# Prompt attention: one of three PSUM banks for the turned probabilities becomes a second value accumulator

## The chip, the cores and the metric

The kernel runs on one core of a Trainium2 chip. Its engines, as the profile names them: PE (TensorE, matmuls; PEld are its weight loads), DVE (VectorE), ACT (ScalarE), POOL (GpSimd) and SP (SyncE, which here only issues transfers). The metric is the device time of one execution in microseconds. Each engine works through its own list of instructions in order and waits on semaphores that the others raise.

## The reference, cut to what matters

The reference is one step of a hybrid layer (a recurrent mixer, a sparse attention, a feed-forward part with a convolution) for a prompt of 1024 tokens and for eight decoding sequences. The change touches the sparse attention of the prompt alone: 8 heads in 2 groups of 4 that share keys and values, head size 64, and three branches whose results are weighted by gates and added.

```python
o_cmp, p_cmp = cmp_attend(q, kc, vc, qpos)
...
o_slc = slc_attend(q, kv_all[:, :, 2], kv_all[:, :, 3], idx, sel_ok, qpos)
o_win = win_attend(q, win_all[:, :, 0], win_all[:, :, 1], qpos, win_kpos)
g = jax.nn.sigmoid(gate_raw.astype(jnp.float32)).reshape(B, T, 3, NSA_KV_HEADS, NSA_GROUP)[..., None]
o = g[:, :, 0] * o_cmp + g[:, :, 1] * o_slc + g[:, :, 2] * o_win
```

Each branch is a masked softmax of scaled scores times values. For a prompt of this length the selected branch takes in all past blocks, so it is causal attention; the window branch sees the last 512 keys; the compressed branch has 63 keys.

## The kernel before, in words

The kernel is a chain of stages, each a block in which all five engines run and at whose end they meet. `prompt_attention` is the stage in question. `project_out` follows it.

**Units.** The work is cut into units: for each of the two head groups one unit of the compressed branch (CMP), which computes the scores of all eight query tiles of 128 rows, and then for each query tile `qt` a unit of the selected branch (SLC) and one of the window branch (WND). Of a unit of SLC or WND the scores of 4 heads over `qt + 1` key blocks (at most 5 for WND) are computed.

**Front half of a unit.** PE computes scores into two PSUM tensors of two banks each (`ps`), filled in turn; one filling is a fill of 1, 2 or 4 heads (L866, L868, L870, L871, for CMP L855 and L858). DVE takes the maximum (L781; L768 to L770 for CMP), ACT the exponential (L694, L686), which releases the fill; DVE turns the sums into coefficients (L794, L795), and POOL scales the probabilities by them (L651).

**Back half of a unit**, three units later (`AHEAD = 3`). For each key block, called a group and numbered `G` through the whole stage (140 of them), PE transposes the probabilities of the four heads, four transposes of 128 x 128 into one bank of `pt` (`turn`, L890). `pt` has three banks, taken in turn (`G % 3`). ACT copies the bank, rounded, to `PTH` (`high_of`, L708, or L704 for the compressed probabilities), and DVE writes what the rounding left to `PTL` (`rest_of`, L803). PE multiplies both by the values and adds into one bank `acc` (`values`, L910 and L911, or L906, L907, L914, L915): one accumulation goes over the SLC and the WND unit of a query tile and the compressed probabilities of that tile. `PTH` and `PTL` have three places in SBUF, and the change leaves them at three.

**Order on PE.** The order is written out by `merged`: turns of unit `i` are interleaved with fills of unit `i + 3`. `values(G - 2)` is called right after `turn(G)`. Ahead of `turn(G)` PE waits for the rest of group `G - 3` (L803), ahead of `values(G)` for the rest of group `G`, and ahead of the first `values` of a query tile for the evacuation of the accumulator by both `half` (ACT, L715) and `lower` (DVE, L808) of the tile before.

**Order on ACT and DVE.** They follow the same list. The evacuation of a tile's accumulator comes after the second group of the next tile: on DVE the rest of that group, the copy `lower`, then two additions of `lower` and `half` into `oT` (L815), which SP writes out.

**Set-up.** Before all this, PE transposes the keys of the second head group in four sets of four transposes (L844) into the banks of `pt` in turn; ACT (L670) and DVE (L745) split each set into two parts. Only the fourth set waits, for the first L745.

**PSUM.** Two tensors of two banks for scores, three banks `pt`, one bank `acc`: all eight.

Of the kernel before, what the change touches and what calls it, by code (L numbers as in the profile page):

```python
# [5 lines left out]
F32 = mybir.dt.float32  # L6
# [7 lines left out]
P = 128  # L14
# [20 lines left out]
SCALE = DK ** -0.5  # L35
# [466 lines left out]
def prompt_attention(nc, io, keep, scratch, consts_sb):  # L502
# [56 lines left out]
    with ExitStack() as ctx:  # L559
# [18 lines left out]
        lower = sb("lower", [64, 512])  # L578
        oT = [sb(f"oT{i}", [P, 2, P]) for i in range(2)]
        ps = [ctx.enter_context(nc.psum_tensor(f"s{i}", [P, T], F32)) for i in range(2)]  # L580
        pt = [ctx.enter_context(nc.psum_tensor(f"pt{i}", [P, 4, P], F32)) for i in range(3)]
        acc = ctx.enter_context(nc.psum_tensor("acc", [P, 512], F32))

        q_in = [sem("q_in0"), sem("q_in1")]
        kT_ready, kH_ready, kL_ready = sem("kT_ready"), sem("kH_ready"), sem("kL_ready")
# [81 lines left out]
        def _(act):  # L667
            for e in range(4):
                act.wait_ge(kT_ready, e + 1)
                nc.scalar.mul(KT[1][:, 0, e // 2, 512 * (e % 2):512 * (e % 2) + 512], pt[e % 3][:].rearrange("p b c -> p (b c)"), SCALE  # L670
                              ).then_inc(kH_ready, 1)

            def second_high(i):
# [23 lines left out]
            def high_of(u, k):  # L697
                G = u.group0 + k
                act.wait_ge(t_ready, G + 1)
                src = pt[G % 3][:].rearrange("p b c -> p (b c)")  # L700
                if u.pair and k == u.groups - 1:
                    if u.qt + u.g > 0:
                        act.wait_ge(pv_ready, pv_before[u.n - 2 if u.qt else u.n - 3])
                    nc.scalar.copy(PcH[:], src).then_inc(h_ready, 1)  # L704
                else:
                    if G >= 3:
                        act.wait_ge(pv_ready, pv_of_group[G - 3])
                    nc.scalar.copy(PTH[:, G % 3, :], src).then_inc(h_ready, 1)  # L708

            def upper_half(u):  # L710
                a = u.g * NQ + u.qt
                act.wait_ge(pv_ready, pv_before[u.n])
                if a >= 1:
                    act.wait_ge(oT_ready, 2 * a)
                nc.scalar.copy(half[:], acc[64:128, :]).then_inc(half_ready, 1)  # L715

            late = None
            for i in range(-AHEAD, NU + 1):
# [22 lines left out]
        def _(dve):  # L741
            for e in range(4):
                dve.wait_ge(kH_ready, e + 1)
                at = (slice(None), e // 2, slice(512 * (e % 2), 512 * (e % 2) + 512))
                nc.vector.scalar_tensor_tensor(KT[1][:, 1][at], pt[e % 3][:].rearrange("p b c -> p (b c)"), SCALE, KT[1][:, 0][at].bitcast(F32),  # L745
                                               ALU.mult, ALU.subtract).then_inc(kL_ready, 1)

            def second_low(i):
# [49 lines left out]
            def rest_of(u, k):  # L798
                G = u.group0 + k
                dve.wait_ge(h_ready, G + 1)  # L800
                src = pt[G % 3][:].rearrange("p b c -> p (b c)")
                hi, lo = (PcH[:], PcL[:]) if u.pair and k == u.groups - 1 else (PTH[:, G % 3, :], PTL[:, G % 3, :])
                nc.vector.tensor_tensor(lo, src, hi.bitcast(F32), ALU.subtract).then_inc(l_ready, 1)  # L803

            def both_halves(u):
                a = u.g * NQ + u.qt
                dve.wait_ge(pv_ready, pv_before[u.n])
                nc.vector.tensor_copy(lower[:], acc[0:64, :]).then_inc(lower_ready, 1)  # L808
                dve.wait_ge(half_ready, a + 1)
                dve.wait_ge(lower_ready, a + 1)  # L810
                if a >= 2:
                    dve.wait_ge(oT_out[a % 2], 16 * (a // 2))
                for odd in range(2):
                    at = lambda x: x.rearrange("p (k o c) -> p k o c", k=2, o=2)[:, :, odd]
                    nc.vector.tensor_tensor(oT[a % 2][64 * odd:64 * odd + 64], at(lower[:]), at(half[:]), ALU.add).then_inc(oT_ready, 1)  # L815
# [21 lines left out]
        @block.tensor  # L837
        def _(pe):
            for e in range(4):
                if e == 3:  # L840
                    pe.wait_ge(kL_ready, 1)
                for b in range(4):
                    keys = kk[:, e // 2, 4 * (e % 2) + b].rearrange("p d x -> p (d x)")
                    last = nc.tensor.transpose(pt[e % 3][:, b, :], keys, ident[:])  # L844
                last.then_inc(kT_ready, 1)

            def scores(u, b):
# [25 lines left out]

            def turn(u, k):
                G = u.group0 + k
                if G >= 3:
                    pe.wait_ge(l_ready, G - 2)
                elif G == 0:
                    pe.wait_ge(kL_ready, 4)
                pair = u.pair and k == u.groups - 1  # L880
                for h in range(R):
# [4 lines left out]
                    else:  # L886
                        if k == 0:
                            pe.wait_ge(p_ready, R * u.dense + h + 1)
                        src = Pr_of(u)[:, h, P * k:P * k + P]
                    last = nc.tensor.transpose(pt[G % 3][:, h, :], src, ident[:])  # L890
                last.then_inc(t_ready, 1)

            def values(u, k):
                G = u.group0 + k
                a = u.g * NQ + u.qt
                out = acc[:]
                pe.wait_ge(l_ready, G + 1)
                if u.kind == SLC and k == 0:
                    if a == NQ:
                        pe.wait_ge(vL_ready, 2)  # L900
                    if a >= 1:
                        pe.wait_ge(half_ready, a)
                        pe.wait_ge(lower_ready, a)
                done = u.kind == WND and k == u.groups - 1
                if u.pair and done:
                    nc.tensor.matmul(out, VC[:, 0, u.g, :], PcH[:], start=False, stop=False)  # L906
# [2155 lines left out]
```

## Time and profile before

| | us |
|---|---|
| median of 3 runs | 2410.34 |
| lowest, highest | 2406.26, 2414.07 |
| the profiled execution | 2406.49 |
| its span, first to last instruction | 2404.7 |
| set-up of the stage (1165 to 1200) | 35.0 |
| main part of the stage (1200 to 1471) | 271.0 |

All rows are from the one profiled execution; times in them are microseconds from the start of its span. Over the whole span PE is busy 2256.3 us (94%), DVE 1307.0 (54%), ACT 945.3 (39%) and POOL 513.0 (21%). The chain of work that ended last lies in the feed-forward stage at the end and says nothing of this stage, so the stage has to be read from its own table of busy time, its waits and its timeline. The mean granted clock of PE is 0.967 of full speed over the span.

### The profile page before, as it was taken

What the parts mean: (1) busy time and instruction counts of PE and PEld (TensorE: products, weight loads), DVE (VectorE), ACT (ScalarE), POOL (GpSimd) and SP (SyncE); (2) the same over time, 40 slices, a digit from 0 to 9 for tenths busy, and PEclk for the clock granted to TensorE, in tenths of its full rate; (3) what the DMA queues carried; (4) which work ended last, traced back from release to release, by engine and by line L of the source; (5) the groups of instructions that cost most, each with busy time, mean ns of one, the idle gap of its engine ahead of it and who ended that gap; (6) DMA issues with size and microseconds to landing.
All of it is one profiled execution on the core that took longest, in us unless ns stands there. A gap on an engine that the chain in (4) does not pass through costs nothing. (4 is left out here: it accounts for less than half of the span.)

```text
span 2404.7 us, 39963 instructions
## 1 busy us (share of the span) xinstructions
PE 2256.3 (94%) x15806; PEld 2032.7 (85%) x15806; DVE 1307.0 (54%) x2975; ACT 945.3 (39%) x1910; POOL 513.0 (21%) x874
## 2 busy tenths in 40 slices
PE   6999999999999999869889898989999999999998
PEld 5999987877778777648767676869999999999998
DVE  5124137767767768743487786543333334355556
ACT  4114124555545544422275675212222222144444
POOL 0001004333324332200187683100000000011110
PEclk9999999999999999879699999989999999999999
DMA  4215726645446544297120112311111111122223
GB/s 122 68 53 188 279 100 214 219 161 182 167 151 217 172 155 133 52 284 229 36 62 5 44 43 72 109 52 49 44 44 52 44 44 44 52 84 80 81 72 119
DMA packets 213557, 263.10 MB, mean 109 GB/s; under 512 B 32658, under 2 KB 180370, under 8 KB 204018
## 3 DMA queue, kind: packets, MB, share of 16 engines
q1 hardware_dynamic: 195240, 159.71, 22.0%
q0 software_dynamic: 18160, 101.27, 12.1%
q8 instruction: 102, 1.67, 0.3%
q14 instruction: 55, 0.45, 0.1%
HBM read 202.76 MB, written 65.05 MB: 111 GB/s over the span
## 5 line engine op out<-in xcount | busy, mean ns | idle before, releaser
L1549 PE MATMUL f<-hH,wH 128*128 128x352 f32 x1056 | 341.4, 323 | 5.2 <-DVE wL L1422 5.2
L1549 PE MATMUL f<-hL,wH 128*128 128x352 f32 x1056 | 339.1, 321 | 0.0
L1549 PE MATMUL f<-hH,wL 128*128 128x352 f32 x1056 | 338.7, 321 | 0.0
L2527 ACT CAST a_XTH<-cpt 64x256 fp32r<-64x256 f32 (+1 forms) x576 | 200.9, 349 | 146.4 <-PE cpt L2734 135.8
L2643 DVE TENSOR_TENSOR a_XTL<-cpt,a_XTH 64x256 fp32r<-64x256 f32 (+1 forms) x576 | 230.3, 400 | 29.8 <-ACT a_XTH L2527 21.5
L1564 PE MATMUL f<-wdH,aH 128*128 128x256 f32 (+1 forms) x792 | 222.1, 285 | 8.7 <-DVE aL L1475 4.8
L1564 PE MATMUL f<-wdL,aH 128*128 128x256 f32 (+1 forms) x792 | 220.1, 284 | 0.0
L2749 PE MATMUL cph<-a_XTH,w1H 128*128 128x512 f32 x512 | 216.4, 423 | 0.0
L2749 PE MATMUL cph<-a_XTH,w1L 128*128 128x512 f32 x512 | 204.1, 399 | 0.0
L2749 PE MATMUL cph<-a_XTL,w1H 128*128 128x512 f32 x512 | 204.1, 399 | 0.0
L1549 PEld LDWEIGHTS f<-hH,wH 128*128 128x128 f32 x1056 | 198.6, 188 | 5.3 <-DVE wL L1422 5.3
L1564 PE MATMUL f<-wdH,aL 128*128 128x256 f32 x704 | 200.3, 285 | 0.0
L1549 PEld LDWEIGHTS f<-hL,wH 128*128 128x128 f32 x1056 | 198.9, 188 | 0.0
L1549 PEld LDWEIGHTS f<-hH,wL 128*128 128x128 f32 x1056 | 198.5, 188 | 0.0
L1422 DVE TENSOR_TENSOR wL<-raw,wH 128x1024 fp32r<-128x1024 f32 x44 | 53.8, 1225 | 225.1 <-ACT wH L1325 222.6
L1475 DVE TENSOR_TENSOR aL<-a_aT,aH 128x1408 fp32r<-128x1408 f32 x64 | 104.0, 1624 | 103.8 <-ACT aH L1363 103.5
L1564 PEld LDWEIGHTS f<-wdH,aH 128*128 128x128 f32 (+1 forms) x792 | 148.2, 187 | 11.0 <-DVE aL L1475 5.5
L1363 ACT CAST aH<-a_aT 128x1408 fp32r<-128x1408 f32 (+1 forms) x72 | 91.4, 1269 | 147.3 <-PE f L1564 147.3
L1564 PEld LDWEIGHTS f<-wdL,aH 128*128 128x128 f32 (+1 forms) x792 | 145.9, 184 | 0.0
L1564 PEld LDWEIGHTS f<-wdH,aL 128*128 128x128 f32 x704 | 136.3, 194 | 0.0
L486 PE MATMUL pj<-wH,xL 128*128 128x256 f32 (+2 forms) x464 | 130.9, 282 | 0.0
L486 PE MATMUL pj<-wH,xH 128*128 128x256 f32 (+2 forms) x464 | 130.8, 282 | 0.0
(486 smaller groups left out, 5358.4 us busy)
## 6 DMA issues: line engine op xcount, KB each, us to landing
raw<-in_w_in POOLq DMA_DIRECT2D x12, 1024.0 KB, 6.1
a_V<-v_s SPq DMA_DIRECT2D x6, 2048.0 KB, 12.1
v_s<-X SPq DMA_DIRECT2D x22, 512.0 KB, 6.2
raw<-in_w_gate SPq DMA_DIRECT2D x22, 512.0 KB, 3.9
raw<-in_w_val SPq DMA_DIRECT2D x22, 512.0 KB, 3.9
wraw<-in_w_down SPq DMA_DIRECT2D x44, 256.0 KB, 4.0
z_tok<-stage SPq DMA_DIRECT2D x48, 128.0 KB, 5.0
a_akq<-hq SPq DMA_DIRECT2D x32, 192.0 KB, 5.3
```

The costliest lines, as they stand in the source:

```text
L486: last = nc.tensor.matmul(bank[u % 8][0:r, 0:nw], xp[:, k, a * P:a * P + r], wp[:, j % 2, k, 0:nw], **flags)
L1363: nc.scalar.copy(aH[:, h, :, 0:r], aT[:, NFH * h:NFH * h + NFH, t * P:t * P + r]).then_inc(aH_ready, 1)
L1422: nc.vector.tensor_tensor(wL[:, a], raw[:, a], wH[:, a].bitcast(F32), ALU.subtract).then_inc(wL_ready, 1)
L1475: nc.vector.tensor_tensor(dst, aT[:, NFH * h:NFH * h + NFH, t * P:t * P + r], aH[:, h, :, 0:r].bitcast(F32), ALU.subtract).then_inc(aL_rea ...
L1549: last = nc.tensor.matmul(bank[3 * a + n][:, 0:w], wp[:, a, k, :], hp[:, k, c0:c0 + w], start=(k + part == 0), stop=(k == KD - 1 and part ...
L1564: last = nc.tensor.matmul(bank[t % 3][0:rows, 0:QW], ap[:, h, j, 0:rows], wp[:, f, :], start=first, stop=final)
L2527: nc.scalar.copy(turned(XTH, u, s, k, g, a), split(bank(at, k)[:], u, k, g, a)).then_inc(h_ready, 1)
L2643: last = nc.vector.tensor_tensor(turned(XTL, u, s, k, g, a), split(bank(at, k)[:], u, k, g, a), hi.bitcast(F32), ALU.subtract)
L2749: last = nc.tensor.matmul(out[:, :, 0:n], w[:, s, k, q, m * P:(m + 1) * P], x[:, s % 2, k, :, q:q + n], **flags)
```

## The change

It makes `pt` two banks and `acc` two banks, taken in turn by query tile (`a % 2`, `a` counts the tiles of both head groups). The waits follow: `turn(G)` waits for the rest of group `G - 2`; the first `values` of a tile waits for the evacuation of the tile before the last one; of the four sets of key transposes the third and the fourth wait, for the first and second L745. The number and form of all computing instructions stay, and so does their order on every engine.

```diff
-        pt = [ctx.enter_context(nc.psum_tensor(f"pt{i}", [P, 4, P], F32)) for i in range(3)]
-        acc = ctx.enter_context(nc.psum_tensor("acc", [P, 512], F32))
+        pt = [ctx.enter_context(nc.psum_tensor(f"pt{i}", [P, 4, P], F32)) for i in range(2)]
+        acc = [ctx.enter_context(nc.psum_tensor(f"acc{i}", [P, 512], F32)) for i in range(2)]
...
-                src = pt[G % 3][:].rearrange("p b c -> p (b c)")
+                src = pt[G % 2][:].rearrange("p b c -> p (b c)")
...
-                nc.scalar.copy(half[:], acc[64:128, :]).then_inc(half_ready, 1)
+                nc.scalar.copy(half[:], acc[a % 2][64:128, :]).then_inc(half_ready, 1)
...
-                nc.vector.tensor_copy(lower[:], acc[0:64, :]).then_inc(lower_ready, 1)
+                nc.vector.tensor_copy(lower[:], acc[a % 2][0:64, :]).then_inc(lower_ready, 1)
...
-                if e == 3:
-                    pe.wait_ge(kL_ready, 1)
+                if e >= 2:
+                    pe.wait_ge(kL_ready, e - 1)
...
-                if G >= 3:
-                    pe.wait_ge(l_ready, G - 2)
+                if G >= 2:
+                    pe.wait_ge(l_ready, G - 1)
...
-                    last = nc.tensor.transpose(pt[G % 3][:, h, :], src, ident[:])
+                    last = nc.tensor.transpose(pt[G % 2][:, h, :], src, ident[:])
...
-                out = acc[:]
+                out = acc[a % 2][:]
                 pe.wait_ge(l_ready, G + 1)
                 if u.kind == SLC and k == 0:
                     if a == NQ:
                         pe.wait_ge(vL_ready, 2)
-                    if a >= 1:
-                        pe.wait_ge(half_ready, a)
-                        pe.wait_ge(lower_ready, a)
+                    if a >= 2:
+                        pe.wait_ge(half_ready, a - 1)
+                        pe.wait_ge(lower_ready, a - 1)
```

## Rows read from the trace of the kernel before

**Rows 1.** Busy time by stretch: PE, PEld, DVE, ACT, POOL, granted clock, DMA.
```profile
1165.00:1200.00 35.00, 30.79 (x135) 29.13 (x135) 17.75 (x22) 8.67 (x27) 5.95 (x5) 0.50 0.12 31
1200.00:1471.00 271.00, 236.00 (x1417) 198.27 (x1417) 220.29 (x347) 181.38 (x400) 205.58 (x126) 0.97 0.11 35
...
1330.70:1334.10 3.40, 2.90 (x11) 1.90 (x10) 3.23 (x5) 1.17 (x2) 0.65 (x1) 0.50 0.14 41
```
**Rows 2.** Waits of PE, 1198 to 1472 (total, times, longest), then those of `acc`.
```profile
PE acc L910 <- DVE a_lower L808: 11.1, 12, 3.5
PE s L866 <- ACT a_Prw L694: 9.6, 7, 3.4
PE s L866 <- ACT a_Prs L694: 8.0, 6, 2.8
...
  DVE a_PTL L803: 25.7, 35
```
**Rows 3.** Timeline of the set-up (start, duration, engine, line; idle before in brackets).
```profile
1167.98 3.65 PE L844 MATMUL pt<-ident,kk 128*128 128x128 f32 x16 [9.00 <-PEq L1582]
...
1169.73 0.69 DVE L745 SCALAR_TENSOR_TENSOR a_KTb<-pt,a_KTb 128x512 fp32r<-128x512 f32 x1 [8.76 <-ACT a_KTb L670]
...
1171.28 0.78 PE L855 MATMUL s<-cmask,eye 128*128 128x512 f32 x1
...
1179.18 1.23 DVE L768 TENSOR_REDUCE a_nmc<-s 128x16 f32<-128x1024 f32 x1 [6.20 <-PE s L858]
```
**Rows 4.** Timeline at the boundary before tile 5, DVE and then PE.
```profile
1277.02 0.67 DVE L808 COPY a_lower<-acc 64x512 f32<-64x512 f32 x1
1277.78 1.66 DVE L815 TENSOR_TENSOR a_oT<-a_lower,a_half 64x256 f32<-64x256 f32 x2
1279.48 0.82 DVE L781 TENSOR_REDUCE a_nm<-s 128x1 f32<-128x640 f32 x1
1280.22 0.68 DVE L803 TENSOR_TENSOR a_PTL<-pt,a_PTH 128x512 fp32r<-128x512 f32 x1
...
1277.84 0.47 PE L910 MATMUL acc<-a_PTH,V2a 128*128 128x512 f32 x1 [1.51 <-DVE a_lower L808]
...
1280.17 0.60 PE L890 MATMUL pt<-ident,a_Prs 128*128 128x128 f32 x4
1280.95 0.50 PE L910 MATMUL acc<-a_PTH,V2a 128*128 128x512 f32 x1 [0.19 <-DVE a_PTL L803]
```
**Rows 5.** Timeline, PE and DVE, around the compressed fills of the second head group.
```profile
1302.75 0.50 PE L910 MATMUL acc<-a_PTH,V2a 128*128 128x512 f32 x1 [0.36 <-DVE a_PTL L803]
...
1309.27 1.23 DVE L768 TENSOR_REDUCE a_nmc<-s 128x16 f32<-128x1024 f32 x1 [2.40 <-PE s L858]
...
1312.90 0.50 PE L910 MATMUL acc<-a_PTH,V2a 128*128 128x512 f32 x1 [1.36 <-DVE a_PTL L803]
...
1318.05 1.23 DVE L768 TENSOR_REDUCE a_nmc<-s 128x16 f32<-128x1024 f32 x1 [3.20 <-PE s L858]
...
1321.75 0.50 PE L910 MATMUL acc<-a_PTH,V2a 128*128 128x512 f32 x1 [0.25 <-DVE a_PTL L803]
```
**Rows 6.** Timeline at the boundary before tile 7, PE and DVE.
```profile
1329.58 0.47 PE L910 MATMUL acc<-a_PTH,V2a 128*128 128x512 f32 x1 [3.55 <-DVE a_lower L808]
...
1329.52 2.10 DVE L815 TENSOR_TENSOR a_oT<-a_lower,a_half 64x256 f32<-64x256 f32 x1
```
**Rows 7.** Timeline near the end of the stage, PE and DVE.
```profile
1463.63 0.60 PE L890 MATMUL pt<-ident,a_Prw 128*128 128x128 f32 x4
1463.98 0.47 PE L910 MATMUL acc<-a_PTH,a_V2b 128*128 128x512 f32 x1
...
1465.44 0.60 PE L890 MATMUL pt<-ident,a_Prw 128*128 128x128 f32 x4
...
1464.88 0.69 DVE L803 TENSOR_TENSOR a_PTL<-pt,a_PTH 128x512 fp32r<-128x512 f32 x1 [0.21 <-ACT a_PTH L708]
```
**Rows 8.** Timeline of PE in the stretch after rows 4.
```profile
1291.08 0.50 PE L866 MATMUL s<-KTa,Qa 128*128 128x512 f32 x1 [0.86 <-ACT a_Prs L694]
```

More of the change, by code:

```diff
@@ L669, in _ @@
                 act.wait_ge(kT_ready, e + 1)
-                nc.scalar.mul(KT[1][:, 0, e // 2, 512 * (e % 2):512 * (e % 2) + 512], pt[e % 3][:].rearrange("p b c -> p (b c)"), SCALE
+                nc.scalar.mul(KT[1][:, 0, e // 2, 512 * (e % 2):512 * (e % 2) + 512], pt[e % 2][:].rearrange("p b c -> p (b c)"), SCALE
                               ).then_inc(kH_ready, 1)
@@ L744, in _ @@
                 at = (slice(None), e // 2, slice(512 * (e % 2), 512 * (e % 2) + 512))
-                nc.vector.scalar_tensor_tensor(KT[1][:, 1][at], pt[e % 3][:].rearrange("p b c -> p (b c)"), SCALE, KT[1][:, 0][at].bitcast(F32),
+                nc.vector.scalar_tensor_tensor(KT[1][:, 1][at], pt[e % 2][:].rearrange("p b c -> p (b c)"), SCALE, KT[1][:, 0][at].bitcast(F32),
                                                ALU.mult, ALU.subtract).then_inc(kL_ready, 1)
@@ L800, in rest_of @@
                 dve.wait_ge(h_ready, G + 1)
-                src = pt[G % 3][:].rearrange("p b c -> p (b c)")
+                src = pt[G % 2][:].rearrange("p b c -> p (b c)")
                 hi, lo = (PcH[:], PcL[:]) if u.pair and k == u.groups - 1 else (PTH[:, G % 3, :], PTL[:, G % 3, :])
@@ L839, in _ @@
             for e in range(4):
-                if e == 3:
-                    pe.wait_ge(kL_ready, 1)
+                if e >= 2:
+                    pe.wait_ge(kL_ready, e - 1)
                 for b in range(4):
                     keys = kk[:, e // 2, 4 * (e % 2) + b].rearrange("p d x -> p (d x)")
-                    last = nc.tensor.transpose(pt[e % 3][:, b, :], keys, ident[:])
+                    last = nc.tensor.transpose(pt[e % 2][:, b, :], keys, ident[:])
                 last.then_inc(kT_ready, 1)
```

## Prediction

> **What bounds the kernel now.** I read the stage table first: the change touches one stage, prompt attention, which has a set-up of 35 us at half clock and a main part of 271 us in which TensorE (PE) is busy 236.0 us and VectorE (DVE) 220.3 us [rows 1]. Neither has much room, so I next asked what each of PE's waits there is for. The matmuls into `acc` wait 11.1 us in 12 places for the copy `lower`, and in 35 places, 25.7 us (matmuls and weight loads together), for the `PTL` rest of their own group; the score fills wait 17.6 us for exponentials [rows 2]. The first of these is what the second accumulator takes away; the second is what losing a bank of `pt` can make worse. Then I followed the timeline of all engines through each boundary between two query tiles and through each stretch with a wait for `PTL`, asking who is late next.
>
> I call the four transposes of a group T (L890), its two copies H (ScalarE, L708) and L (DVE, L803), its two matmuls into the accumulator V (L910, L911), and the score matmuls F. PE's order is T(n), V(n-2), often F, T(n+1), V(n-1).
>
> **Part 1, the accumulator: a wait of 11.1 us goes, but DVE is late behind it.** The boundary before tile 5 is the pattern. V waits 1.51 us until `lower` is copied at 1277.69 (1277.02 + 0.67) [rows 4]. But DVE itself runs on without a gap: two additions into `oT` to 1279.44, a maximum at 1279.48, and then the L at 1280.22, which ends at 1280.90 [rows 4]. PE's V after the next F and the next two T waits for just that L, and starts at 1280.95 [rows 4]. If V goes 1.5 us earlier at the boundary, PE arrives earlier and stands before the same L. The whole 1.51 us is given back. In the next stretch a fill waits 0.86 us for an exponential [rows 8], whose maximum hangs on DVE, so PE's lateness or earliness is wiped out there once more. The same holds at the tile-7 boundary: the wait is 3.55 us, but the next L can't begin before the `oT` additions are done, the first of which takes 2.10 us from 1329.52 [rows 6]. The early boundaries are followed by fill waits of the kind of rows 2. Where neither holds (tiles 3 and 4), waits of 0.2 to 0.5 us may survive in part. Bounds: 0 to 11.1 us of gain; I take 0.2 us, since each boundary I followed has DVE without a gap behind it.
>
> **Part 2, two banks for `pt`.** T(n) now waits for L(n-2), not L(n-3). V(n-2), right behind T(n), waits for L(n-2) in both kernels. So the wait is not longer, but it stands one T earlier: T used to be done under it and now follows it. T before its V costs 0.35 us (1463.63 to 1463.98) [rows 7]. Queued behind the wait on PE are this V and the next F, and behind T hang H and L. If every one of the 35 waits paid it, that would be 12.3 us; where a DVE wait or an exponential wait follows, it is hidden. At 1280.17, for instance, T would start at 1280.95 and V at 1281.3, 0.35 us late, and the fill wait of 0.86 us takes it up [rows 4, 8]. I find it uncovered in two places.
>
> First, the end of the first half. V waits 0.36 us at 1302.75; behind it come the long compressed-score fills, and DVE waits 2.40 us for PE. V waits 1.36 us at 1312.90, with another such fill behind it, for which DVE waits 3.20 us. V waits 0.25 us at 1321.75 [rows 5]. With DVE waiting for PE, nothing hides the three blocks: 3 x 0.35 = 1.05 us. For the two-bank rounds after the next boundary, where groups again follow each other without fills, I add 0.25 us, a round and a half of the 0.18 us worked out next. Sum 1.3 us.
>
> Second, the stretch at the very end, which has no fills. In it a group takes PE 0.905 us (T at 1463.63 and, two groups on, at 1465.44). The L of the T at 1463.63 ends at 1465.57 (1464.88 + 0.69), so T to end of L is 1.94 us [rows 7]. T two groups on is at 1465.44, 0.13 us before that. It would now start 0.05 us behind it (that is the lag of V behind L at 1280.90 in rows 4), at 1465.62: 0.18 us for each two groups, or 0.995 us a group instead of 0.905. This stretch holds the last 18 groups or so, with the last boundary in its midst. Up to that boundary I count 0.35 us for a wait at the head of the stretch and two pairs of groups of 0.18 = 0.7 us, by which L, and so `lower` behind it on DVE, comes later; then 0.15 us for the first T behind the boundary, and four pairs of 0.18 = 0.7 us to the end. Sum 1.6 us (rounded up). The last V ends the stage, so this has no cover.
>
> **Part 3, the set-up.** The third of the four sets of key transposes now waits for the first L745. The 16 transposes run from 1167.98 to 1171.28, 0.206 us each, so the third set started at 1169.63; the first L745 ends at 1170.42 (1169.73 + 0.69) [rows 3]. The third set starts 0.8 us later; the fourth waits for the second L745, done by then. PE's fills follow at once, and DVE waits 6.20 us for the second one [rows 3], so no other work hides it: 0.8 us. Its bounds are 0 (if the exponentials later in the set-up take it up) and 0.85.
>
> **The sum**, against the profiled execution (2406.49 us, span 2404.7 and 1.8 around it): 0.8 + 1.3 + 1.6 - 0.2 = +3.5 us, 2410.0. The median of the runs shown lies 3.85 us above that execution, so I forecast 2410.34 + 3.5 = 2413.8 us. A measurement of this kernel can tell about 0.3%, 7.2 us, from no change (2403.1 to 2417.6); this is within it.
>
> **Rivals.** (a) *The boundary waits pay in full.* If DVE's order is looser than the timeline makes it look, PE gets its 11.1 us: 2410.3 - 11.1 + 3.7 = 2402.9 us, faster. For it: the waits are PE's longest named ones in the stage, and PE is the busiest engine. Against it: the DVE rows behind each boundary are without gaps. This is also where a rule of the Trainium skill bears, Perfetto Trace Analysis, section "Matmuls": independent matmul groups should rotate through different PSUM banks, so that the evacuation of one overlaps the matmuls of the next. By that rule the time would come out as in this rival. The same rule speaks against the change for `pt`, whose groups rotate through fewer banks.
>
> (b) *Each wait costs its block.* PE pays 0.35 us at each of the 35 waits for `PTL`, because every two-bank round closes a loop of T, H and L of 1.99 us (1.94 + 0.05). It decides from the point where PE needs less than 2 us for two groups. Then 12.3 + 0.8 = 13.1 us: 2423.4 us, slower. For it: the end stretch does run at 1.81 us for two groups. Against it: with a fill between them two groups take longer than the loop, 3.1 us from the V at 1277.84 to the V at 1280.95 [rows 4], and 17.6 us of fill waits can take a late T up.
>
> (c) *The change moves nothing that counts.* Parts 2 and 3 are hidden after all, in the 35 us in which PE is idle in the main part (271.0 - 236.0) [rows 1], and part 1 gives nothing either: 2410.3 us, give or take 1. Against it: at the very end PE has no idle time to hide them in.
>
> (d) *The clock.* At 1330.7 the granted clock is 0.5 for 3.4 us, right behind the wait of 3.55 us [rows 1, 6]. With the change that wait is cut short or split by T waiting for L, and other idle times shift. One such stretch more or less is at most 1.7 us either way; it widens the range, and is no case of its own.
>
> **Chances.** The forecast 0.65 (2411 to 2417), (c) 0.12, (a) or a good part of it 0.08, (b) or a good part of it 0.15. Of the forecast's own share a little lies past 2417.6. So faster by over 0.3% is 0.07, within 0.3% 0.78, slower 0.15. For 8 in 10 the range takes in (c) with the spread of the runs below it (2406.26 to 2414.07 before, about 4 us each way) and half of (b): 2406 to 2420 us.
>
> **What would show it.** In the profile after: no wait of V for `lower`, or nearly none, but a wait of T (L890) for `PTL` of about the size that V had, and V without one. In the end stretch T at a distance of 1.99 us for two groups instead of 1.81. The first L768 of the set-up about 0.8 us later. DVE's busy time the same, and its waits for PE at the compressed fills longer. If the stage's main part, 271 us before, is 268 us or less, part 1 was wrong: DVE did not hold PE. If it is over 280 us, there are loops with a fill in them that close on the second bank, and part 2 was too small.

## The result and the profile after

The changed kernel takes 2419.54 us, the median of 6 runs (2416.99 to 2420.56), against 2409.79 us for the kernel before on the same chip (6 runs, 2406.26 to 2414.07). The ratio is 1.0037, 95% interval 1.0025 to 1.005: 9.75 us slower, by a little over the 0.3% that can be told from no change. I had forecast 3.5 us more and gave most of the chance to "within 0.3%". The time lies inside the range, near its upper end, but outside the 2411 to 2417 us that I had called the forecast.

The profiled execution took 2420.56 us (span 2418.8). The stage views follow: the set-up, the main part and one half-clock stretch, which answer to [rows 1], with the same columns.

```profile
1173.25:1208.25 35.00, 30.36 (x134) 28.77 (x134) 16.95 (x22) 7.84 (x24) 5.12 (x4) 0.50 0.12 31
1209.25:1485.10 275.85, 235.95 (x1417) 195.75 (x1417) 220.22 (x347) 181.71 (x399) 205.08 (x125) 0.97 0.11 35
1343.40:1346.80 3.40, 3.40 (x14) 2.80 (x13) 1.35 (x3) 1.18 (x2) 0.00 (x0) 0.50 0.10 28
```

In the main part PE and DVE are busy as long as before, to 0.1 us (236.0 and 220.3 there), and the part takes 4.9 us more. So the loss is all in waiting. The waits of PE between 1206 and 1487 (in all, times, longest) answer to [rows 2]. The first line is one of before that belongs to them, the waits of PE's matmuls alone for the rest of their own group:

```profile
PE acc L910 <- DVE a_PTL L803: 5.4, 14, 1.4
```
```profile
PE pt L890 <- DVE a_PTL L803: 17.6, 14, 2.5
PE s L866 <- ACT a_Prw L694: 13.4, 8, 3.4
PE s L866 <- ACT a_Prs L694: 7.4, 7, 3.0
PE acc L910 <- DVE a_PTL L803: 0.6, 2, 0.4
```

The wait for `lower` (11.1 us) is gone, as the change means it to be. A wait of T for L of 17.6 us stands there instead, and the fills wait 20.8 us for exponentials where they waited 17.6. The waits for DVE came to 11.1 + 5.4 = 16.5 us before and come to 17.6 + 0.6 = 18.2 now; with the 3.2 us more of the fills this is the 4.9 us. The boundary before tile 5 [rows 4] shows where the 1.51 us went. Timeline, DVE and then PE:

```profile
1286.25 0.67 DVE L808 COPY a_lower<-acc 64x512 f32<-64x512 f32 x1
1287.01 1.66 DVE L815 TENSOR_TENSOR a_oT<-a_lower,a_half 64x256 f32<-64x256 f32 x2
1288.70 0.82 DVE L781 TENSOR_REDUCE a_nm<-s 128x1 f32<-128x640 f32 x1
1289.44 0.68 DVE L803 TENSOR_TENSOR a_PTL<-pt,a_PTH 128x512 fp32r<-128x512 f32 x1
...
1285.59 0.48 PE L910 MATMUL acc<-a_PTH,V2a 128*128 128x512 f32 x1
1290.18 0.66 PE L890 MATMUL pt<-ident,a_Prs 128*128 128x128 f32 x4 [2.09 <-DVE a_PTL L803]
1290.59 0.47 PE L910 MATMUL acc<-a_PTH,V2a 128*128 128x512 f32 x1
```

V goes at 1285.59 without a wait, even before the copy of the finished accumulator begins. DVE runs the same four operations without a gap, and PE waits 2.09 us for the last of them, where it had waited 1.51 + 0.19 us before. V is 0.41 us behind its T now; it stood alone behind the wait in rows 4.

In the set-up, the third set of key transposes waits 0.56 us and the fourth follows it without a wait (PE and DVE rows, answering to [rows 3]):

```profile
1176.23 1.94 PE L844 MATMUL pt<-ident,kk 128*128 128x128 f32 x8 [8.99 <-PEq L1582]
...
1178.73 1.97 PE L844 MATMUL pt<-ident,kk 128*128 128x128 f32 x8 [0.56 <-DVE a_KTb L745]
...
1188.26 1.23 DVE L768 TENSOR_REDUCE a_nmc<-s 128x16 f32<-128x1024 f32 x1 [6.20 <-PE s L858]
```

From the first transpose to this L768 are 12.03 us, and 11.20 before (1167.98 to 1179.18): 0.83 us more.

To compare executions I set the start of the first key transpose (of its weight load, 0.03 us ahead of the matmul) to zero and read where the L of chosen groups begins (0 to 69 are the first head group, 70 to 139 the second). "Stage" runs from this zero to the end of the last `oT` addition. All are read from the timelines.

| kernel | L of group 0 | 45 | 69 | 115 | 139 | 0 to 139 | stage |
|---|---|---|---|---|---|---|---|
| before | 33.28 | 128.72 | 175.76 | 271.95 | 300.56 | 267.28 | 304.19 |
| changed | 34.08 | 129.67 | 179.61 | 275.74 | 306.42 | 272.34 | 310.06 |

The stage is 5.87 us longer: 0.80 in the set-up, 0.15 up to group 45, 2.90 from there to the end of the first head group, nothing beyond 0.1 from 70 to 115, and 2.07 in the last 24 groups. How much of this is the change's and how much the clock's is taken up behind the experiments. The spans of the two profiled executions differ by 14.1 us; 8.25 us of that lie ahead of the stage, where both kernels have the same instructions in the same order. Over the 14 profiled executions (of 13 kernels, the changed one twice) the stage began between 1167.95 and 1178.05, on average at 1172.7 for those with three banks of `pt` and at 1172.3 for those with two. So these 8.25 us are not the change's.

### The profile page after: what moved, and what is told of

The parts are those of the page before. It is cut to its first block and busy times, and to the rows that moved or that the text cites. A ratio compares the mean times of both kernels' runs of the same rounds, so it can differ in the third digit from the quotient of the medians.

```text
span 2418.8 us, 39963 instructions
## 1 busy us (share of the span) xinstructions
PE 2261.9 (94%) x15806; PEld 2032.5 (84%) x15806; DVE 1309.3 (54%) x2975; ACT 947.0 (39%) x1910; POOL 510.5 (21%) x874
```

## The experiments

Ratios are against the kernel before, measured on the same chip beside each.

**1. The early wait alone.** Three banks and one accumulator stay; T waits one group earlier, as if there were two banks.

```diff
-                if G >= 3:
-                    pe.wait_ge(l_ready, G - 2)
+                if G >= 2:
+                    pe.wait_ge(l_ready, G - 1)
```

> The kernel before with three banks and one accumulator, but the turn of group G waits for the rest of group G-2, as two banks would make it; the set-up is left as before. My theory (the early wait is the whole cost inside the main part, the second accumulator gives nothing): the main part grows by what the changed kernel's trace shows without its set-up, 5.86 - 0.80 = 5.1 us, and the time by about 5 us over before. Rival (the second accumulator does pay some us, which the early wait eats up in the changed kernel): this kernel has the early wait and the old accumulator wait both, so it is slower than before by clearly more than 5 us, up to 5 + 11 us, and waits for the lower half stay at 11 us in its profile.

Measured: 2414.02 us (12 runs) against 2411.67 (25 runs), ratio 1.0008 (0.9993 to 1.0022). PE's waits between 1200 and 1495:

```profile
PE pt L890 <- DVE a_PTL L803: 12.1, 13, 2.6
...
PE acc L910 <- DVE a_lower L808: 7.3, 12, 1.2
```

Groups 0 to 139 take 272.71 us, 5.4 more than before and 0.4 more than with the whole change. So the early wait makes the main part's loss in the trace by itself. The medians show less of it, 2.4 us (interval -2 to +5) where I had expected about 5. This kernel still waits 7.3 us for `lower`, and the changed kernel, which doesn't, is no more than 0.4 us faster over the same groups. The stage as a whole was only 2.3 us longer than before, because this execution's set-up was 3 us shorter (L of group 0 at 30.20); more on that below.

**2. The accumulator set free without a second bank.** The copies `half` and `lower` take constants from SBUF (`VC`) instead of `acc`, and V waits for neither. It leaves out the use of the accumulated values.

```diff
-                nc.vector.tensor_copy(lower[:], acc[0:64, :]).then_inc(lower_ready, 1)
+                nc.vector.tensor_tensor(lower[:], vc, vc, ALU.add).then_inc(lower_ready, 1)
...
-                    if a >= 1:
-                        pe.wait_ge(half_ready, a)
-                        pe.wait_ge(lower_ready, a)
```

> The kernel before with three banks, in which both evacuation copies read constant values from SBUF instead of the accumulator, and the first values of a tile wait for no evacuation. It leaves out the use of the value accumulator, so the attention output is not computed; the copies, additions and their order stay. It shows what a free second accumulator is worth without the loss of a bank. My theory: 0 to 0.5 us faster than before inside the stage, since DVE is late behind each boundary; no wait for the lower half is left, and the waits for PTL grow by about the same 11 us. Rival (the boundary waits pay in full): 11 us faster, 2399 us.

Measured: 2414.1 us (12 runs), ratio 1.0022 (1.0008 to 1.0037); groups 0 to 139 take 271.04 us, 3.8 more than before. The wait is gone, and V waits for L in its place:

```profile
PE acc L908 <- DVE a_PTL L803: 15.5, 15, 2.8
```

The experiment isn't clean: its substitute for `lower` cost DVE 14.2 us where the copy cost 10.8 (one took 3.13 us). That is 3.4 us (its additions took 1.0 us less), which may be most of what the kernel lost. What it says is that with three banks and no wait for the accumulator a gain of the size of the 11.1 us doesn't appear; one of a few us could hide behind the substitute's cost.

**3. The second accumulator undone**, in the changed kernel.

```diff
-        acc = [ctx.enter_context(nc.psum_tensor(f"acc{i}", [P, 512], F32)) for i in range(2)]
+        acc = ctx.enter_context(nc.psum_tensor("acc", [P, 512], F32))
...
-                    if a >= 2:
-                        pe.wait_ge(half_ready, a - 1)
-                        pe.wait_ge(lower_ready, a - 1)
+                    if a >= 1:
+                        pe.wait_ge(half_ready, a)
+                        pe.wait_ge(lower_ready, a)
```

> The changed kernel with its second accumulator undone: two banks of pt, one acc and its old waits, the eighth bank unused; the set-up waits as in the changed kernel. My theory (the second accumulator gives nothing and costs nothing): the main part of the stage, from the first to the last PTL rest, takes 272 to 274 us as in the two profiles of the changed kernel, and the median is within 2 us of the changed kernel's, so 7 to 10 us over before. Rival 1 (the second accumulator pays part of what the bank costs): slower than the changed kernel by 3 us or more. Rival 2 (the two accumulators themselves account for what the changed kernel, 9 to 10 us over before, lies above the kernel with the early wait and one accumulator, 2.4 us over before): 2 to 5 us over before.

Measured: 2417.6 us (12 runs) against 2408.12 (17 runs), ratio 1.0034 (1.0018 to 1.005). Groups 0 to 139 take 272.44 us and the stage 310.15, where the changed kernel has 272.34 and 310.06.

```profile
PE pt L890 <- DVE a_PTL L803: 10.4, 13, 1.9
...
PE acc L910 <- DVE a_lower L808: 7.3, 12, 1.2
```

10.4 + 7.3 = 17.7 us of waits, where the changed kernel has 17.6 + 0.6. Beside two banks of `pt`, the second accumulator moves 7.3 us of wait from V to T and is worth 0.1 us. The median is 9.5 us over before, as I had expected (7 to 10).

**4. The early wait at the end only** (groups from 116 on), a single execution.

```diff
-                if G >= 3:
+                if G >= 2 and G >= 116:
+                    pe.wait_ge(l_ready, G - 1)
+                elif G >= 3:
                     pe.wait_ge(l_ready, G - 2)
```

> The kernel before with the early wait (rest of group G-2 instead of G-3) for groups 116 and up alone, the stretch at the end of the stage. My theory: from group 115 to group 139 the stage grows by 2.1 us, as it did in the changed kernel, and nothing before that; two groups of the end stretch take 2.06 us instead of 1.81. Rival (the cost there came from what the early wait did to the order of things before): less than 1 us.

Measured: 2408.59 us. From group 115 to 139 it takes 30.67 us, 28.61 before: 2.06 us, against 2.07 in the changed kernel. T, on PE's timeline:

```profile
1464.91 0.66 PE L892 MATMUL pt<-ident,a_Prw 128*128 128x128 f32 x4
1465.86 0.66 PE L892 MATMUL pt<-ident,a_Prw 128*128 128x128 f32 x4
1466.97 0.66 PE L892 MATMUL pt<-ident,a_Prw 128*128 128x128 f32 x4
```

Two groups take 2.06 us (1464.91 to 1466.97), and 1.81 before. Up to group 115, where this kernel has the instructions and waits of the kernel before, it took 1.35 us less than that, which shows how far two executions of the same work differ.

**5. The early wait everywhere else** (not in groups 46 to 69, nor from 116 on), a single execution.

```diff
-                if G >= 3:
+                if G >= 2 and not 46 <= G < 70 and G < 116:
+                    pe.wait_ge(l_ready, G - 1)
+                elif G >= 3:
                     pe.wait_ge(l_ready, G - 2)
```

> The kernel before with the early wait for all groups but those of the two places where I hold that it costs (groups 46 to 69 and 116 up). My theory: it costs nothing there, 0 to 0.3 us between group 0 and 45 and between 70 and 115. Rival (it costs a block of 0.35 to 0.4 us at each wait for PTL, ten of which lie there): 3 us or more.

Measured: 2414.08 us. By its numbers my expectation of 0 to 0.3 us missed: from group 0 to 45 it took 1.60 us more than before, and from 70 to 115 0.61 us less. But the distance to the kernel before moves only at stretches in which one of the two has the clock at 1.2 GHz (up to group 9, from 54 to 64, and from 70 to 82); from group 13 to 48 it stays at one value to 0.01 us, and from 83 to 113 to 0.03. Where PE's V waited for its L before (1280.95 and 1424.19), V now comes 0.4 us late for six groups (35 to 40, 105 to 110), L doesn't move, and V is on time again behind them. With 4 this shows that outside the two places of the prediction the early wait costs nothing while the clock is whole. Its own time says nothing, since its stage began at 1178.05.

**6. The set-up's waits alone**, in the kernel before.

```diff
-                if e == 3:
-                    pe.wait_ge(kL_ready, 1)
+                if e >= 2:
+                    pe.wait_ge(kL_ready, e - 1)
```

> The kernel before with the set-up's waits of the changed kernel alone (third set of key transposes behind the first L745, fourth behind the second); nothing else is changed. Two measurements of the changed kernel were 9 to 10 us over before, while the traces put 5.9 us in the stage. Theory A (the set-up wait costs its 0.8 us, the rest is the spread of executions): 0 to 2 us over before. Theory B (the gap it puts into the set-up also keeps PE at the lower clock: of the traces so far the ones with a set-up wait of this kind all had the first maximum 12.06 us after the first key transpose, those without had 11.2 or 8.1 us): 3 to 5 us over before.

Measured: 2413.09 us (12 runs) against 2411.51 (17 runs), ratio 1.0006 (0.9991 to 1.0021). L of group 0 is at 34.08 (33.28 before), groups 0 to 139 take 266.80, and the stage 304.49. The set-up is 0.80 us longer in the trace; the times, 1.6 us more as in theory A, can't tell it from nothing.

**7. The changed kernel with its set-up free.** The four sets of key transposes use the two banks of `pt` and the two of `acc`, so none waits.

```diff
+        first = [x[:].rearrange("p b c -> p (b c)") for x in pt] + [x[:] for x in acc]
...
-                if e >= 2:
-                    pe.wait_ge(kL_ready, e - 1)
...
-                    last = nc.tensor.transpose(pt[e % 2][:, b, :], keys, ident[:])
+                    last = nc.tensor.transpose(first[e][:, P * b:P * b + P], keys, ident[:])
```

> The changed kernel with the four sets of key transposes in four banks (two of pt, two of acc), so that none of them waits; the main part is that of the changed kernel. Theory A: 0.8 us under the changed kernel, so 8 us over before by the medians so far. Theory B: 4 us under the changed kernel, about 5 us over before, and in the profile the first maximum 8.1 or 11.2 us after the first key transpose instead of 12.06.

Measured: 2420.51 us (6 runs), ratio 1.004 (1.0025 to 1.0055). Its profiled execution, 2413.71 us, is the shortest of the six; L of group 0 is at 30.15 there, groups 0 to 139 take 271.87 and the stage 305.64. The stage's execution is 4.4 us shorter than the changed kernel's, 3.9 of it ahead of group 0. The median didn't come down with the wait: 9.0 us over before (interval 6 to 13) fits the first theory's 8 and not the second's 5, though this execution's set-up is of the short kind that the second had named.

**8. The wait at the boundary made longer**, in the kernel before: the first V of a tile waits for the additions into `oT` too, not for the copy alone.

```diff
                         pe.wait_ge(lower_ready, a)
+                        pe.wait_ge(oT_ready, 2 * a)
```

> The kernel before, but the first values of a tile wait also for the two additions that follow the copy into lower on DVE, 0.9 to 1.7 us later at each of 15 boundaries (2.6 us at one). DVE, ACT and POOL do what they did. My theory (DVE holds the stage behind a boundary, and PE's wait there costs nothing): PE's wait at the boundaries grows from 11 to 25 us or more, and the stage grows by 0 to 2 us. Rival (a microsecond of PE's wait at a boundary is a microsecond of the stage, so that taking the wait away should have paid): the stage grows by 13 us or more.

Measured: 2421.18 us (7 runs) against 2409.42 (18 runs), ratio 1.0052 (1.0034 to 1.0071).

```profile
PE acc L911 <- DVE a_oT L815: 30.7, 14, 6.2
```

The wait is 30.7 us where it was 11.1, and groups 0 to 139 take 281.62 us, 14.3 more: 0.7 us for each microsecond of wait. I had held that PE has room there for a longer wait, since it has none to gain from a shorter one, and that was wrong. PE and DVE are close to each other at a boundary: whichever is made later is the one that counts. This execution also has more stretches at 1.2 GHz (eight between its set-up and its end, 37 us together, and the kernel before four with 14 us), so a part of the 14.3 us is the clock's. Not all of it: from group 13 to 48 it takes 5.0 us more, with one stretch of 3.4 us at 1.2 GHz where before had none, and that can't cost more than 1.7.

**9. A copy taken from DVE.** The additions into `oT` read the lower half in the accumulator and the copy `lower` goes; once in the changed kernel, once in the one before.

```diff
-                nc.vector.tensor_copy(lower[:], acc[a % 2][0:64, :]).then_inc(lower_ready, 1)
...
-                    nc.vector.tensor_tensor(oT[a % 2][64 * odd:64 * odd + 64], at(lower[:]), at(half[:]), ALU.add).then_inc(oT_ready, 1)
+                    nc.vector.tensor_tensor(oT[a % 2][64 * odd:64 * odd + 64], at(acc[a % 2][0:64, :]), at(half[:]), ALU.add).then_inc(oT_ready, 1)
...
-                        pe.wait_ge(lower_ready, a - 1)
+                        pe.wait_ge(oT_ready, 2 * (a - 1))
```

> The changed kernel (two banks, two accumulators) without the copy into lower: the two additions read the lower half straight from the accumulator. It takes 16 copies of 0.67 us = 10.8 us off DVE. If DVE holds the stage at the boundaries, as my theory says, the stage gets shorter by about 0.7 us at each boundary whose following stretch DVE holds, 5 to 10 us less than the changed kernel. Rival (PE's early wait and its loops hold the stage, and DVE doesn't): less than 2 us.

> The kernel before with the same edit: additions straight from the one accumulator, no copy into lower, and PE waits for the additions instead of the copy. DVE is relieved by the same 10.8 us, but PE is released after two additions (0.8 to 1.7 us, 2.5 at one tile) instead of a copy of 0.67 us. My theory: as DVE holds the boundaries and PE's release there doesn't matter, this gains nearly as much as the edit in the changed kernel, 5 to 9 us against before. Rival (PE's release at the boundaries matters): it gains less than 2 us, or loses.

Measured: from the changed kernel 2396.79 us (7 runs), ratio 0.9948 (0.9929 to 0.9967) against the kernel before; from the kernel before 2398.1 us (7 runs), ratio 0.9955 (0.9938 to 0.9971). The stage takes 294.19 and 294.79 us. Groups of DVE's instructions, the kernel before first, then the changed kernel without the copy (busy us, mean ns, idle before):

```profile
L815 DVE TENSOR_TENSOR a_oT<-a_lower,a_half 64x256 f32<-64x256 f32 x32 | 20.3, 634 | 2.0
L808 DVE COPY a_lower<-acc 64x512 f32<-64x512 f32 x16 | 10.8, 674 | 1.3 <-PE acc L915 1.3
```
```profile
L813 DVE TENSOR_TENSOR a_oT<-acc,a_half 64x256 f32<-64x256 f32 x32 | 13.3, 417 | 3.1 <-ACT a_half L715 2.0 <-issue 0.6
```

DVE has 10.8 + (20.3 - 13.3) = 17.8 us less to do, and groups 0 to 139 take 256.59 us, 15.8 less than in the changed kernel, where I had expected 5 to 10. DVE's work is what held the stage. In the kernel with one accumulator and three banks of `pt`, PE waits 14.6 us in 13 places for the additions, and its groups 0 to 139 take 258.01 us. This isn't a test of the accumulator's bank alone, since the two kernels differ in `pt` and the set-up too. Up to group 115, where the early wait costs least, the kernel with two accumulators is 2.6 us ahead (227.8 and 230.4), with more of its time at 1.2 GHz (20 us in the main part, and 14); at the end it loses 1.2. So with the copy gone the second accumulator seems to be worth 2 us or more, which the lost bank of `pt` eats up.

**10. All that helped together.** Experiment 9 in the changed kernel, the free set-up of 7, and from group 124 on, where no fill is left, transposes rotate through four banks, two of them in the score buffer, which stands idle by then. The cut shows how the bank is chosen; the copies and waits follow it.

```diff
+        def bank(G):
+            if G >= END and G % 4 >= 2:
+                return ps[0][:, 512 * (G % 2):512 * (G % 2) + 512]
+            return pt[G % 2][:].rearrange("p b c -> p (b c)")
...
```

> The kernel with additions straight from the two accumulators, and with both losses of the second bank mended where banks are idle: the four sets of key transposes of the set-up go to four banks (two of pt, two of acc) without a wait, and from group 124 on, where no score fills are left, the groups rotate through four banks, two of them from the idle score banks. My theory: 0.8 us back in the set-up and about 1.8 us back at the end, so the stage is 2.6 us shorter than with direct additions alone (294.2 to 291.6 us), and the end stretch runs at 0.905 us a group. Rival (at the end H and L hold PE, not the banks): the set-up gives 0.8 us and the end nothing.

Measured: 2395.54 us (6 runs) against 2409.42 (18 runs), ratio 0.9942 (0.9926 to 0.9958). It is 13.9 us faster than the kernel before and 23.0 us faster than the changed one, which ran beside it (experiment 11); from experiment 9 it can't be told apart by its time. From group 115 to 139 it takes 27.15 us where experiment 9 has 28.83, 1.7 us back of the 1.8 expected. Its stage took 285.7 us and not 291.6, 3.9 us of that because its set-up was a short one (L of group 0 at 30.15). T goes at steady distances of 0.90 us in either kind of bank:

```profile
1449.26 0.60 PE L902 MATMUL s<-ident,a_Prw 128*128 128x128 f32 x4
1450.16 0.60 PE L902 MATMUL pt<-ident,a_Prw 128*128 128x128 f32 x4
1451.06 0.60 PE L902 MATMUL pt<-ident,a_Prw 128*128 128x128 f32 x4
1451.96 0.60 PE L902 MATMUL s<-ident,a_Prw 128*128 128x128 f32 x4
```

**11. The changed kernel once more**, nothing altered, since the times had it 4 us slower than the trace explained.

> The changed kernel once more, beside the kernel before on this chip. In its first profile it was 14.1 us over the profile of before, of which 5.9 us in the stage and 8.2 us ahead of it, where the two kernels have the same instructions; the medians differed by 9.75 us. My theory (the part ahead of the stage varies by several us from execution to execution whatever the kernel, the stage costs 5.9 us): the medians now differ by 5 to 8 us. Rival (the change costs something ahead of the stage too): 9 to 10 us again, and the start of the key transposes again near 1176 us in the profile.

Measured: 2418.5 us (12 runs) against 2409.42 (18 runs), ratio 1.0038 (1.0026 to 1.005): 9.1 us, 6 to 12 by the interval. I had expected 5 to 8; the size came out as in the rival, but the start of the stage didn't. Its stage took 311.83 us, 7.6 more than before, and began at 1173.47.

## Why the prediction was right and wrong

**Part 1 (0.2 us of 11.1).** Right, as far as was measured. DVE stands behind each boundary wait; experiments 1 and 3 differ from the changed kernel by 0.4 and 0.1 us in the main part. Rival (a), that the waits pay in full, is out. With it goes the rule of the Trainium skill that I had named (Perfetto Trace Analysis, section "Matmuls") as a reason for a gain here: for `acc` the bank it asks for brought 0.1 us. In its other direction, for `pt`, the trace agrees with it: with fewer banks to rotate through, the main part took 5 us more. My reason went too far, though. Experiment 8 shows that PE has no room at a boundary for a later release, and I had read "DVE is busy" as if it had.

**Part 3 (0.8 us).** Right: 0.80 in the changed kernel and in experiment 6.

**Part 2, the end stretch (1.6 us).** The place and the mechanism were right, the size was 2.06 (experiment 4). The sum of the loop was T to end of L, 1.94, and 0.05. Here is that loop after, answering to [rows 7]:

```profile
1473.08 0.66 PE L890 MATMUL pt<-ident,a_Prs 128*128 128x128 f32 x4 [1.14 <-DVE a_PTL L803]
1473.49 0.47 PE L910 MATMUL acc<-a_PTH,a_V2b 128*128 128x512 f32 x1
1474.04 0.60 PE L890 MATMUL pt<-ident,a_Prs 128*128 128x128 f32 x4
1475.14 0.66 PE L890 MATMUL pt<-ident,a_Prs 128*128 128x128 f32 x4
...
1474.39 0.69 DVE L803 TENSOR_TENSOR a_PTL<-pt,a_PTH 128x512 fp32r<-128x512 f32 x1 [0.77 <-ACT a_PTH L708]
```

T at 1473.08 to T at 1475.14 is 2.06 us, for which I had 1.99. Four transposes behind a wait take 0.66 us, and 0.60 when PE comes to them without stopping (1474.04); so L ends 2.00 us behind the start of T and not 1.94. The loss for each two groups is 0.25 instead of 0.18. The distance to the kernel before grows by 0.39 at the head of the stretch (group 123), for which I had 0.35, and then in seven steps of 0.21 to 0.25. I had taken T's duration from rows in which it didn't wait, for a case in which it would.

**Part 2, the end of the first head group (1.3 us): 2.9 in the trace, 1.5 to 1.9 of it the change's.** Nine executions differ in nothing here but T's wait, the wait for `lower` and the places where PE's clock is at 1.2 GHz (granted 0.50). The third column gives the place of that stretch behind group 57, in us from the start of this group's L; some have another one ahead of it.

| execution | T waits for | 1.2 GHz behind 57 | groups 45 to 57 | 57 to 69 |
|---|---|---|---|---|
| before | L(n-3) | 3.1 to 6.5 | 30.89 | 16.15 |
| experiment 4 | L(n-3) | 1.9 to 5.3 | 31.86 | 15.60 |
| experiment 6 | L(n-3) | 0.6 to 7.4 | 30.27 | 16.64 |
| experiment 5 | L(n-3) | 3.4 to 10.2 | 30.11 | 17.90 |
| experiment 1 | L(n-2) | 2.8 to 9.6 | 31.58 | 18.38 |
| changed | L(n-2) | 5.6 to 9.0 | 31.96 | 17.97 |
| experiment 11 | L(n-2) | 6.0 to 9.4 | 31.58 | 17.98 |
| experiment 3 | L(n-2) | 2.1 to 5.5 | 31.96 | 16.75 |
| experiment 7 | L(n-2) | none | 31.57 | 16.63 |

The changed kernel and experiment 7 have the same instructions and waits here and differ by 1.34 us from group 57 to 69, with the stretch at 1.2 GHz and without it. Experiments 1 and 5 differ in the wait, while their stretches at 1.2 GHz lie alike: 1.47 us up to group 57 and 0.48 behind it. Of the 1.47, 0.40 is one short operation of DVE (L769) that took 0.57 us in one and 0.17 in the other; the rest, 1.07 us, is the three blocks behind the waits of [rows 5], for which I had 1.05. They show as DVE waiting longer for PE at the compressed fills, experiment 5 first, then experiment 1:

```profile
1317.88 1.23 DVE L768 TENSOR_REDUCE a_nmc<-s 128x16 f32<-128x1024 f32 x1 [2.38 <-PE s L858]
1326.23 1.23 DVE L768 TENSOR_REDUCE a_nmc<-s 128x16 f32<-128x1024 f32 x1 [2.77 <-PE s L858]
```
```profile
1314.22 1.23 DVE L768 TENSOR_REDUCE a_nmc<-s 128x16 f32<-128x1024 f32 x1 [2.77 <-PE s L858]
1322.96 1.23 DVE L768 TENSOR_REDUCE a_nmc<-s 128x16 f32<-128x1024 f32 x1 [3.11 <-PE s L858]
```

The 0.48 behind group 57, for which I had 0.25, isn't in the rounds at the boundary (0.08) but in one more such block, 0.40, at group 69. PE's V waits there too in the kernel before (0.58 and 0.47 us, at 1341.89 and 1344.46), and I had left these two waits out of my list.

At the boundary before tile 7 itself the trace shows where the third bank goes. DVE behind its two additions, in experiment 5 (old wait) and experiment 1 (early wait), both with the stretch at 1.2 GHz on it:

```profile
1339.94 1.89 DVE L803 TENSOR_TENSOR a_PTL<-pt,a_PTH 128x512 fp32r<-128x512 f32 x3
1343.42 0.69 DVE L803 TENSOR_TENSOR a_PTL<-pt,a_PTH 128x512 fp32r<-128x512 f32 x1 [1.59 <-ACT a_PTH L708]
```
```profile
1337.37 1.29 DVE L803 TENSOR_TENSOR a_PTL<-pt,a_PTH 128x512 fp32r<-128x512 f32 x2
1339.89 0.69 DVE L803 TENSOR_TENSOR a_PTL<-pt,a_PTH 128x512 fp32r<-128x512 f32 x1 [1.23 <-ACT a_PTH L708]
```

While DVE is held up by its copy and its additions, PE can put three groups into three banks, and only two into two. DVE then works off three L in one run, or two. This looks like a loss of an L's time, but DVE only waits earlier instead of longer: the sixth L begins 6.69 and 6.76 us behind the first. With the clock whole the difference is larger, up to 0.6 us (4.4 us in experiment 4, which has 0.7 us of its stretch there, and 5.0 in experiment 7). What does cost is the clock: while it is at 1.2 GHz four transposes take 1.05 us and not 0.60, just where T, H and L follow each other one at a time. In the changed kernel this lies at 1343.40 to 1346.80, the third of the windows above, 5.6 us behind the L of group 57, and before it lies 3.1 us behind [rows 1]. So rival (d), the clock, has a good part in the 2.9 us. The early wait is 1.5 us by experiments 1 and 5 (1.07 + 0.48), or 1.9 by the averages of the table (49.3 us from group 45 to 69 with it, 47.4 without). The other 1.0 to 1.4 us are how the two executions' stretches at 1.2 GHz happen to lie. No run shows that the change moves them.

**The trace's sum** is 0.80 + 0.15 + 2.90 + 2.07 = 5.9 us for the forecast's 3.5. Two terms of the forecast were too small, T behind a wait (0.5 us at the end) and the block left out at group 69 (0.2), and 1.0 to 1.4 us were the clock's; the gain of 0.2 us for part 1 didn't show, and 0.15 us came up to group 45. Rival (b), that each wait costs its block, is out: between groups 5 and 45, and from 70 to 115, the distance to the kernel before ends within 0.1 us of where it began, and experiment 5 shows the late V being made up. Its price was wrong as well. The 35 waits and 25.7 us of [rows 2] count matmuls and weight loads together; matmuls alone wait 14 times, 5.4 us, so (b) should have been 14 x 0.35 + 0.8 = 5.7 us and not 13.1. That 5.7 comes near the trace's 5.9 is chance, since only about five of the 14 waits cost their block. The upper end of my range, 2420 us, is half of the 13.1 above the forecast; with half of 5.7 it would have been near 2417. That the measured 2419.54 us lies inside the range is luck. The test that I had named (main part over 280 us or under 268) came out between the two, at 275.9.

**What stays open.** The medians put the change at 9.75, 9.1 (experiment 11) and, with one accumulator, 9.5 us, and the traces at 5.9, 7.6 and 6.0. So 2 to 4 us are not located. They are hardly the main part's: groups 0 to 139 took 271.9, 272.3 and 274.2 us in the three executions with the changed kernel's main part, and 266.8 and 267.3 in the two with that of before, on average 5.8 us more. The second accumulator isn't their cause (experiment 3). A candidate is the set-up's length, which the next section has: with the change's waits the set-up was never one of the short ones. That would be worth up to some 3 us in the median, but experiment 6 has 1.6 us for the set-up's waits (interval -2 to +5) and experiment 7 no gain without them. Both intervals are too wide to rule it in or out.

## What to carry to other kernels

Before a buffer is moved from one rotation to another, ask of each what its engine partner does when the wait ends: a wait with a busy engine behind it gave nothing back (11.1 us of waits here, 0.1 us of gain), though making it longer did cost. A wait that moves ahead of one more block costs that block wherever no other wait follows that takes it up, five times 0.3 to 0.4 us here, and a loop of producer and consumer pays in each round. List all the waits, by matmuls alone, before pricing some of them, and price a block that will stand behind a new wait by rows in which such a block does stand behind a wait. Before a difference of a us or two between two traces is explained, compare executions of the same instructions: here they differed by as much, by where the clock was low. And where two engines are close to each other, take work from the one that holds the stage: one copy less brought 13 to 15 us, where a bank brought none.

## What the runs showed of the hardware

**Additions that read one input from the accumulator don't slow down.** The 32 additions took 407 to 419 ns with one input in PSUM (experiment 9), and 416 to 2101 ns with both in SBUF, with the same median. Both kernels have additions at the place of the longest one, beside the same operation of POOL (before: 1329.52, and POOL's L657 from 1327.73; experiment 9: 1326.43, and L657 from 1325.40):

```profile
1327.73 3.62 POOL L657 TENSOR_TENSOR a_Pc<-a_Pc,a_cfc 128x2048 f32<-128x2048 f32 x1 [7.91 <-DVE a_cfc L790]
```
```profile
1325.40 3.62 POOL L657 TENSOR_TENSOR a_Pc<-a_Pc,a_cfc 128x2048 f32<-128x2048 f32 x1 [9.15 <-DVE a_cfc L790]
...
1326.43 0.86 DVE L813 TENSOR_TENSOR a_oT<-acc,a_half 64x256 f32<-64x256 f32 x2
```

Two of them take 0.86 us there, and one took 2.10 us in the kernel before. Seven of the 17.8 us that DVE saved come from this, which I hadn't looked for. The Trainium skill (SBUF — State Buffer, section "Who interferes with whom") says that a DVE instruction with two inputs in SBUF contends with a GpSimd instruction that reads SBUF, and that one with at most one doesn't, outside the two-port modes; the rows agree.

**The set-up has lengths of its own.** From the first key transpose to the first L it took 33.3, 30.2 or 27.1 us in the seven kernels that have the old set-up: 33.3 three times, 30.2 three times, 27.1 once. In the five executions with the new waits it took 34.0 to 34.1, and in the two with four banks 30.2. In the long ones the granted clock is 0.50 (1.2 GHz) in one stretch of 37 to 44 us, beginning 5 to 7 us ahead of the first key transpose; in the short ones that stretch is broken by 3.4 us at 2.4 GHz (6.8 us in the shortest), and the set-up is shorter by about as much. PE was busy 30.79 of 35 us in the set-up of the kernel before, all of it at half clock [rows 1]. One profiled execution of each kernel is too little to say whether the change alters how often each comes.

**The stage began up to 10 us apart**, 1167.95 to 1178.05, behind the same instructions. A difference of two spans of this kernel means little below that; the stage has to be read from its own start.
